# Value and gate projections by seven block products, with later modulation tiles, in a two-block transformer kernel

**Profiler page.** One profiled execution on the slowest core, in us unless ns is written; L12 is line 12 of the kernel. 1 busy time (PEld: TensorE's weight loads), 2 busy tenths in 40 slices (PEclk: granted clock), 3 DMA queues, 4 the chain that ended last, 5 costly groups with the idle time before them and its releaser, 6 DMA issues.

```text
span 1597.6 us, 27109 instructions
## 1 busy us (share of the span) xinstructions
PE 1321.6 (83%) x11680; PEld 738.9 (46%) x11680; DVE 460.3 (29%) x978; ACT 281.7 (18%) x629; POOL 135.7 (8%) x290
## 2 busy tenths in 40 slices
PE   7999999999999877877877799888895666666675
PEld 4856887878553322222322288677431222212221
DVE  2266156321643222222222334553500000000001
ACT  0101225640121011101101214342211101101001
POOL 4000022000100000000000005121200000000000
PEclk9999999999999899799888999999998877878878
DMA  9899583224479999999999780301999999999997
GB/s 326 317 386 382 150 295 134 106 85 158 183 310 427 427 428 428 427 429 430 427 427 428 294 323 17 122 19 40 418 370 428 429 427 428 429 428 427 428 427 302
DMA packets 93734, 513.99 MB, mean 322 GB/s; under 512 B 10777, under 2 KB 23370, under 8 KB 69074
## 3 DMA queue, kind: packets, MB, share of 16 engines
q1 hardware_dynamic: 88546, 502.84, 77.9%
q0 software_dynamic: 3392, 9.26, 1.6%
q10 hardware_dynamic: 1712, 0.66, 0.2%
HBM read 507.84 MB, written 3.15 MB: 320 GB/s over the span
## 4 chain that ended last, share of the span: by engine, by line
PE 52%; DMA 42%; DVE 2%; issue 2%; SPq 2%; ACT 1%; DVEq 0%; POOL 0%; ACTq 0%
PE ps L1577 41%; DMA ring<-in_exp_w 19%; DMA arena<-in_w_e_down 17%; DMA ring<-in_w_e_up 5%; PE ps L2402 5%; PE ps L1682 1%; PE ps L1884 1%; DMA ring<-in_ada_w 1%; SPq L659 1%; PE ps L2163 1%; SPq L653 0%; PE ps L1835 0%; PE ps L1831 0%; SPq L677 0%; PE ps L2415 0%
## 5 line engine op out<-in xcount | busy, mean ns | idle before, releaser
L1577 PE MATMUL ps<-ring,arena 128*32 128x512 f32 (+4 forms) x1844 | 265.0, 643 | 84.4 <-DMA ring<-in_exp_w 81.1
L1577 PE MATMUL ps<-ring,hTs 128*32 128x512 f32 (+2 forms) x992 | 215.0, 637 | 42.0 <-DMA ring<-in_w_e_up 25.1
L1577 PE MATMUL ps<-hTs,ring 128*128 128x256 f32 (+1 forms) x992 | 215.2, 381 | 0.0
L1577 PEld LDWEIGHTS ps<-ring,arena 128*32 128x32 f32 (+1 forms) x1844 | 81.6, 127 | 250.2 <-issue 164.4
L1577 PEld LDWEIGHTS ps<-hTs,ring 128*128 128x128 f32 (+1 forms) x992 | 182.3, 188 | 29.8 <-issue 5.0
L1577 PEld LDWEIGHTS ps<-ring,hTs 128*32 128x32 f32 (+1 forms) x992 | 75.9, 137 | 153.2 <-issue 100.6
L1577 PE MATMUL ps<-arena,vv 128*32 128x512 f32 (+1 forms) x464 | 76.3, 782 | 85.0 <-DMA arena<-in_w_e_down 80.6
L3234 DVE COPY hTs<-ps 64x512 f32<-64x512 f32 x32 | 22.2, 693 | 255.3 <-PE ps L1577 255.3
L1577 PE MATMUL ps<-arena,hTs 128*32 128x512 f32 x480 | 93.5, 625 | 0.0
L1293 ACT COPY arena<-ps 128x512 f32<-128x512 f32 x32 | 18.8, 586 | 373.9 <-PE ps L2141 373.9
L1577 PEld LDWEIGHTS ps<-arena,vv 128*32 128x32 f32 (+1 forms) x464 | 15.4, 130 | 130.0 <-DMA arena<-in_w_e_down 89.1
(11 more groups left out here) (479 smaller groups left out, 1482.8 us busy)
## 6 DMA issues: line engine op xcount, KB each, us to landing
ring<-in_exp_w SPq DMA_DIRECT2D x89, 2048.0 KB, 21.8
arena<-in_w_e_down SPq DMA_DIRECT2D x27, 2048.0 KB, 25.9
ring<-in_w_e_gate SPq DMA_DIRECT2D x24, 2048.0 KB, 31.4
ring<-in_w_e_up SPq DMA_DIRECT2D x24, 2048.0 KB, 37.6
ring<-in_w_in SPq DMA_DIRECT2D x20, 2048.0 KB, 15.6
ring<-in_ada_w SPq DMA_DIRECT2D x8, 2048.0 KB, 15.8
arena<-in_w_e_up SPq DMA_DIRECT2D x8, 2048.0 KB, 34.7
arena<-in_w_e_gate SPq DMA_DIRECT2D x8, 2048.0 KB, 33.0
```

The lines of the kernel that those rows point to most:

```text
L1577: return nc.tensor.matmul(o, lhsT, rhs, start=start, stop=stop)
```

**Starting point.**

- median of 3 runs: 1600.8 us (1596.6 to 1601.75)
- the profiled execution: 1599.52 us, span 1597.6 us
- TensorE, busy: 1321.6 us (83%)
- VectorE, ScalarE, GpSimd, busy: 460.3, 281.7, 135.7 us
- HBM, over the span: 320 GB/s
- chain that ended last, by engine: PE 52%, DMA 42%, DVE 2%

**Reference program.**

```python
c_act = jax.nn.silu(c)
mod = c_act @ ada_w[l] + ada_b[l]                 # 1024 x 6144
sh1, sc1, g1, sh2, sc2, g2 = jnp.split(mod, 6, axis=-1)
h = _layer_norm(x) * (1 + sc1[:, None]) + sh1[:, None]
proj = h @ w_in[l] + b_in[l]                      # 256 x 1024 by 1024 x 8728
(hq, hf, hi, hg, nq, kc, vc, ks, vs, kw, vw, ngate, mg_h, mg_n) = jnp.split(proj, split_idx, axis=-1)
# hi: value, hg: gate; inside _hgrn2:
f = lb + (1 - lb) * jax.nn.sigmoid(f_raw)
log_f = jnp.log(f)
k = 1 - f
```

**Modification.** The four value and gate tiles are each multiplied as a 2 x 2 block product with seven products in place of eight (tokens halved, the inner dimension halved, the columns halved; each product is 4 matmuls of 256 columns). GpSimd forms the sums and differences of the activations and, in place, of the weights; VectorE combines the seven results and adds the bias. No modulation tile stands among the value and gate tiles any more: four of them come later, up to the tile of `kvw`, and the last three are summed within their own ring slots. The fold is in two parts, `adasum` (five tiles) after `kvc`, and `adasum2` (three) after the small gate product. The scaling of the forget gate moves from VectorE to ScalarE.

```diff
-UNUSED = 5
+UNUSED = 4
@@ PLAN1
-("v", 4), ("g", 4), ("unused", UNUSED), ("nq", 4), ("adasum", 1), ("kvc", 2), ("ks", 1), ("vs", 2), ("kw", 1), ("vw", 2), ("gateT", 1), ("part", 2)
+("v", 8), ("g", 8), ("unused", UNUSED), ("nq", 4), ("kvc", 2), ("adasum", 1), ("ks", 1), ("vs", 2), ("kw", 1), ("vw", 2), ("gateT", 1), ("adasum2", 1), ("part", 2)
@@ the list w
-                if n == 2:
+                for _ in range(0 if name in ("v", "g") else 2 if c == 4608 else 1):
                     w.append(("ada", kxn(A["ada_w"], 512 * late_ada), (8, 512), None))
                     late_ada += 1
@@ tile_read
             if n in ada_tiles:
-                eng.wait_ge(S("ada_summed"), ada_tiles.index(n) + 2)
+                if ada_tiles.index(n) < 5:
+                    eng.wait_ge(S("ada_summed"), ada_tiles.index(n) + 2)
+                else:
+                    is_full(eng, J("adasum2"))
...
-        ada_parts = [arena(4 + 3 * (i // 4))[:, 512 * (i % 4):512 * (i % 4) + 512] for i in range(8)]
+        ada_parts = [arena(4)[:, 512 * i:512 * i + 512] for i in range(4)]
+        ada_parts += [arena(7)[:, 0:512]] + [slot(n, (8, 512))[:, 0, :] for n in ada_tiles[5:8]]
@@ GpSimd
+            summed_up(HS_[0], hT[:, 0:4, P:T], hT[:, 4:8, P:T], ALU.add)
...
+            for m, name in enumerate(("v", "v", "g", "g")):
...
+                summed_up(WT3, wt[:, 4:8, hi], wt[:, 0:4, hi], ALU.subtract)
+                summed_up(wt[:, 0:4, hi], wt[:, 0:4, hi], wt[:, 0:4, lo], ALU.subtract)
...
+                summed_up(WT2, wt[:, 4:8, hi], wt[:, 0:4, hi], ALU.subtract)
...
+                summed_up(row[:, hi], row[:, hi], row[:, lo], ALU.subtract)
...
+                summed_up(wt[:, 4:8, lo], WT2, wt[:, 4:8, lo], ALU.subtract)
@@ ScalarE
+            for h in range(HEADS):
+                ins = nc.scalar.activation(F[:, h, :], F[:, h, :], ACT.Identity, bias=lb[:, h:h + 1],
+                                           scale=omlb[:, h:h + 1])
@@ TensorE
-                    for t in range(TT):
-                        ins, j = token_half(name, 2 * i + t, slot(n, (8, 512)), 0, 512, hT, t)
-                        fills(ins, j)
+            def seventh(j, half, src, wt):
+                for k in range(4):
+                    ins = mm(bank(j)[:, 256 * half:256 * half + 256], src[:, k, :], wt[:, k, :], k == 0, k == 3)
+                return ins
...
+                seventh(j, 0, hT[:, 0:4, 0:P], wt[:, 0:4, lo])
+                fills(seventh(j, 1, hT[:, 4:8, 0:P], wt[:, 4:8, lo]), j)
...
+                pe.wait_ge(S("sums_ready"), 5 + 5 * m)
+                fills(seventh(j, 1, HS_[2], WT3), j)
...
             n = tile("kvc")
             for c in range(2):
                 chunk_pair("kvc", c, slot(n, (8, 512)), 256 * c, hT)
+            fold_ada("adasum", [(i, slice(0, P)) for i in range(5)])
...
             fills(ins, j)
+            fold_ada("adasum2", ((5, slice(0, 64)), (5, slice(64, P)), (6, slice(0, P)), (7, slice(0, P))))
             for i in range(2):
                 n = tile("cw1")
@@ VectorE
-            for h in range(HEADS):
-                ins = ts(F[:, h, :], F[:, h, :], omlb[:, h:h + 1], lb[:, h:h + 1], ALU.mult, ALU.add)
-            say(ins, "forget_in")
-            ada_tile(2)
...
             for name, dst in (("v", V), ("g", G)):
                 for i in range(2):
-                    rows_added(name, i, lambda t: dst[:, t, i * 512:i * 512 + 512], lambda t: (name, 2 * i + t))
-                    ada_tile({"v": 3, "g": 5}[name] + i)
+                    rows_combined({"v": 0, "g": 2}[name] + i, name, i, dst)
...
+            ada_tile(2)
...
+            ada_tile(3)
+            ada_tile(4)
```

More of the change, by code:

```diff
@@ L118 @@
 N_VEC = 23
-PLAN1 = [("hT", 2), ("mod", 1), ("modc", 1), ("q", 4), ("hTb", 2), ("vec", 1), ("rel", 3), ("f", 4), ("v", 4), ("g", 4), ("unused", UNUSED), ("nq", 4), ("adasum", 1),
-         ("kvc", 2), ("ks", 1), ("vs", 2), ("kw", 1), ("vw", 2), ("gateT", 1), ("part", 2), ("KT", 4), ("gate", 1), ("hid", 2), ("att", 4),
+PLAN1 = [("hT", 2), ("mod", 1), ("modc", 1), ("q", 4), ("hTb", 2), ("vec", 1), ("rel", 3), ("f", 4), ("v", 8), ("g", 8), ("unused", UNUSED), ("nq", 4), ("kvc", 2), ("adasum", 1), ("ks", 1), ("vs", 2), ("kw", 1), ("vw", 2), ("gateT", 1), ("adasum2", 1), ("part", 2), ("KT", 4), ("gate", 1), ("hid", 2), ("att", 4),
          ("kcmp", 1), ("vcmp", 1), ("hg", 3 * HEADS + 4), ("OHT", 3),
@@ L290, in last_job @@
                 return J({"gate": "gateT", "cw1": "part"}[name], i)
-            if name in ("q", "f", "v", "g", "nq", "kvc", "br", "wout2"):
+            if name in ("v", "g"):
+                return J(name, 4 * i + 3)
+            if name in ("q", "f", "nq", "kvc", "br", "wout2"):
                 return J({"wout2": "y2"}.get(name, name), 2 * i + 1)
@@ L330, in build @@
         V, G = v3(arena(5), TT), v3(arena(6), TT)
+        HS_ = [v3(arena(8)[:, 512 * i:512 * i + 512], 4) for i in range(4)]
+        WT2, WT3 = v3(arena(2)[:, 0:1024], 4), v3(arena(2)[:, 1024:2048], 4)
         NQ = v3(arena(8), HEADS)
@@ L886, in _, with summed_up @@
             load(relrow.rearrange("h (r i) n -> (h r) i n", i=8), relsb.unsqueeze(1).to_broadcast([P, 8, 2 * T]), "rel_stored")
+            def summed_up(dst, a, b, op):
+                nc.gpsimd.tensor_tensor(dst, a, b, op).then_inc(S("sums_ready"), 1)
+            for j in range(4):
+                is_out(pool, jH(j))
+            summed_up(HS_[0], hT[:, 0:4, P:T], hT[:, 4:8, P:T], ALU.add)
+            pool.wait_ge(S("sums_ready"), 1)
+            summed_up(HS_[1], HS_[0], hT[:, 0:4, 0:P], ALU.subtract)
+            summed_up(HS_[2], hT[:, 0:4, 0:P], hT[:, 0:4, P:T], ALU.subtract)
+            pool.wait_ge(S("sums_ready"), 2)
+            summed_up(HS_[3], hT[:, 4:8, 0:P], HS_[1], ALU.subtract)
+            lo, hi = slice(0, 256), slice(256, 512)
+            for m, name in enumerate(("v", "v", "g", "g")):
+                n, i = [n for n, t in enumerate(w) if t[0] == name][m % 2], m % 2
+                wt, row = slot(n, (8, 512)), brow[:, m % 3 * 512:m % 3 * 512 + 512]
+                before = (("v", 0), ("v", 4), ("g", 0))[m - 1] if m else None
+                pool.wait_ge(loaded[n % RING], load_count(n))
+                if before:
+                    is_full(pool, J(before[0], before[1] + 1))
+                summed_up(WT3, wt[:, 4:8, hi], wt[:, 0:4, hi], ALU.subtract)
+                summed_up(wt[:, 0:4, hi], wt[:, 0:4, hi], wt[:, 0:4, lo], ALU.subtract)
+                pool.wait_ge(S("sums_ready"), 6 + 5 * m)
+                if before:
+                    is_full(pool, J(before[0], before[1] + 2))
+                summed_up(WT2, wt[:, 4:8, hi], wt[:, 0:4, hi], ALU.subtract)
+                pool.wait_ge(bloaded[m % 3], 16 * (m // 3 + 1))
+                summed_up(row[:, hi], row[:, hi], row[:, lo], ALU.subtract)
+                pool.wait_ge(S("sums_ready"), 7 + 5 * m)
+                is_full(pool, J(name, 4 * i))
+                summed_up(wt[:, 4:8, lo], WT2, wt[:, 4:8, lo], ALU.subtract)
             pool.wait_ge(S("rel_stored"), 16)
@@ L906, in heads_root @@
                 rsqrt(st[:, 150 + 4 * i:154 + 4 * i], st[:, 150 + 4 * i:154 + 4 * i])
-            all_out(pool, "v", 4)
+            all_out(pool, "v", 8)
             is_out(pool, J("vs", 1))
@@ L1088, in _ @@
             act.wait_ge(S("c_loaded"), 16)
-            nc.scalar.activation(ccol[:, 0:8], ccol[:, 0:8], ACT.Silu).then_inc(S("c_silu"), 1)
+            nc.scalar.activation(ccol[:, 0:8], ccol[:, 0:8], ACT.Silu).then_inc(S("c_loaded"), 1)
             def parts(j, dst, i):
@@ L1128, in _ @@
                 chunks("f", j, F, ACT.Sigmoid, 8)
+            act.wait_ge(S("ada_summed"), 1)
+            for j in range(4):
+                is_out(act, J("f", j))
+            for h in range(HEADS):
+                ins = nc.scalar.activation(F[:, h, :], F[:, h, :], ACT.Identity, bias=lb[:, h:h + 1],
+                                           scale=omlb[:, h:h + 1])
+            ins.then_inc(S("forget_out"), 1)
             for i in range(4):
-                is_out(act, J("g", i))
+                is_out(act, J("g", 4 * (i // 2) + 3))
                 gi = G[:, i % 2, (i // 2) * 512:(i // 2) * 512 + 512]
@@ L1133, in _ @@
             ins.then_inc(S("gates_ready"), 1)
-            act.wait_ge(S("forget_in"), 2)
+            act.wait_ge(S("forget_out"), 2)
             nc.scalar.activation(L[:], F[:], ACT.Ln).then_inc(S("forget_out"), 1)
@@ L1140, in _ @@
                 chunks("kvc", j, kvc, ACT.Identity, 40)
-            act.wait_ge(S("forget_in"), 3)
+            act.wait_ge(S("forget_in"), 2)
             is_full(act, J("adasum"))
@@ L1725, in _ @@
                     chunk_pair("f", 2 * i + c, slot(n, (8, 512)), 256 * c, hT)
-            for name in ("v", "g"):
-                for i in range(2):
-                    n = tile(name)
-                    for t in range(TT):
-                        ins, j = token_half(name, 2 * i + t, slot(n, (8, 512)), 0, 512, hT, t)
```

(80 more changed lines are left out.)

**Predicted.** The prediction took TensorE to bound the stretch from 58 to 217 us; -5.8 (products) + 1 (fold) + 12.7 (wait) gave about +8 us, most reaching the end: 1609 us, range 1602 to 1616, chance of slower 0.80.

**Effect.** The edit cost 0.97% of the run time.

| | before | with the change |
|---|---|---|
| median | 1601.1 us (6 runs, 1596.6 to 1601.75) | 1615.5 us (6 runs, 1614.68 to 1618.95) |
| ratio | 1 | 1.0097 (95% interval 1.0088 to 1.0107) |
| span of the profiled execution | 1597.6 us | 1615.9 us |

The change is slower by about 1.0%, 14.1 to 17.1 us by the interval. The medians are 14.4 us apart, and the ratio alone makes 15.5 us. That is the forecast direction, but nearly twice the forecast 8 us and at the upper end of the forecast range. The spans of the two profiled executions differ by more, 18.3 us, as the one with the change was slower than the median and the one before was faster.

A forecast was written before the change was run, and what follows sets the result against it.

The forecast's parts named there:

- That the stretch is TensorE's, so that time counts in full there: From 58 to 217 us the chain of waits runs through TensorE's products almost alone, so saved or lost time counts fully.
- The rival: Expert stretch: its transfers do not hang on this one and swallow the wait; products' saving remains, 1595 us; chance faster 0.09.
- That seven products save 5.8 us: Value and gate products on TensorE: 224 records of 256 columns take 49.3 us instead of 55.1 us, 5.8 us less.
- That GpSimd stays ahead: Value and gate tiles: GpSimd's sums take about 10.4 us a tile, against 12.3 us of products.
- That one more fold product costs about 1 us: Fold of the modulation sums: one more fold product, and its turn, add about 1 us.
- That the second weight is there 13 to 15.9 us after the fold and then needs half the products, so that 11 to 14 us are lost: Compression weights after adasum2: their products' 3.7 us become 15 to 18 us, with nothing else for TensorE to do.
- The mechanism: The first compression weight takes the sixth modulation tile's slot, so its load starts only after adasum2; the second queues behind it.
- the term for the wait: TensorE's wait for the two compression weights after adasum2, entered in the sum as +12.7 us.

**Why the prediction had the direction right and the size wrong.**

The main cause: in the changed kernel TensorE stands still for the two compression weights. The sixth modulation tile is summed in its own ring slot, the slot is free only after the second fold of these sums (`adasum2`), the first compression weight takes that slot, and TensorE wants it right after that fold. From the end of the fold to the end of the weights' products 22.4 us pass (209.8 to 232.2 us), where the products took 3.6 us before: 18.8 us lost, nearly all of it the transfers of the two weights, 2 MB each. With that one sum moved to free SBUF, and nothing else, the kernel took 1596.2 us instead of 1615.5 us.

**That the stretch is TensorE's, so that time counts in full there: right.** The key transposes, which follow the weights' products, start 14.8 us later, the first head of the recurrence 15.2 us later (244.7 against 229.5 us), and the median is 14.4 us longer. The rival, that the expert stretch is paced by its own transfers and swallows the delay, didn't happen: its first weight load starts 15.2 us later (389.6 against 374.4 us), and so does its last (897.3 against 882.1 us).

**That seven products save 5.8 us: right in kind, 6.6 us in fact.** The price per record had been taken from a group of 64 records whose 14.1 us count the end of each of its two pieces in full: a piece of 32 records is listed with 7.07 us, but the next one starts 6.91 us after it. In an unbroken row 224 records take 48.35 us. With all three in-place sums moved to free SBUF and value and gate put back to eight products, so without the wait, the kernel took 1601.9 us against 1595.6 us with seven, so 6.3 us reach the end.

**That GpSimd stays ahead: right.** A sum of 1024 columns was forecast at 2.46 us from one of 256 columns, and took 2.35 to 2.44 us on average; all sums of weights took 10.3 us a tile, against 12.1 us of products, and TensorE shows no wait for one. The Trainium skill, "GPSIMD Engine Reference", section "Elementwise — side-by-side cycle accounting", has 4497 ns for 2048 columns of fp32 on GpSimd. Half of it, 2.25 us, is an estimate for 1024 columns; the trace agrees, with 4 to 8% more.

**That one more fold product costs about 1 us: too small.** The second fold, of three sums, takes 2.0 us by itself (207.77 to 209.8 us), and the first one, of five, takes 1.9 us, as did the one fold of eight before. So splitting it added a whole second fold, 2.0 us; in these three the number of sums did not set the time.

**That the second weight is there 13 to 15.9 us after the fold and then needs half the products, so that 11 to 14 us are lost: this step failed.** It was there after 18.8 us (209.83 to 228.62), and 18.8 us were lost. The mechanism was right, and the term for the wait was too small: 12.7 us in the sum, 18.8 us measured. From the upper end, 14 us, three shares lead there. The landing of 15.9 us counts from the second load's own issue, which comes 1.34 us after the first one's, as in the kernel before (1.35 us); the prediction counted it from the fold: 1.4 us. The landing took 17.4 us: 1.5 us; why it took longer stays open, as the same load in the same place landed after 16.1 us in the run in which idle products filled the waits. And the last half of the products ran at a granted clock of 0.50, in 3.6 us instead of 1.85 us: 1.7 us. (The first half was slow too, 3.4 us, but it was done 5.2 us before the second weight came.) The lower end of 13 us had no row behind it. In all six traces the pair needed 17.2 to 18.7 us from the first issue to the second landing, so the row to go by was the pair's, not one load's: with the 17.3 us of the kernel before (169.58 to 186.8 us) the loss would have been put at about 15.5 us, by an estimate.

How slow the transfers are shows in windows of four microseconds: while the two weights come in, the queues move 291 to 304 GB/s, and 387 GB/s once the next tiles do. The 4.2 MB of the two at about 295 GB/s are 14.2 us. The compression weights arrive in runs of 512 bytes (128 columns of fp32), the next tiles in runs of 2 KB; that the length of the runs makes the difference was not tested alone.

By measured terms, up to the first head of the recurrence: 0.5 (the products began later, 87.23 against 86.76 us) - 6.6 (products) + 2.0 (second fold) + 18.8 (wait and slow products) + 0.4 (transposes at the lower clock) = 15.1 us. The trace has 15.2 us there; between the medians 14.4 us were measured, and 15.5 us by the ratio. In the profiled executions the distance is 14.7 us when the first expert weight of the second block is loaded (1016.75 against 1002.09 us) and 18.3 us at the end; executions of the kernel before alone lie between 1596.6 and 1603.6 us, so these last few microseconds are not put down to the change.

The forecast sum was -5.8 + 1 + 12.7 = 8 us. The direction came out because the mechanism, the slot, was right. That the products and the fold did not add to the miss is luck: 0.8 us too little saved and 1.0 us too little charged nearly cancel. The size missed because the wait was priced by the time of one load from its own issue, without its turn in the queue and without what TensorE loses after the wait.

**What to carry to other kernels.**

To sum in place in a ring slot saves SBUF, but it moves the release of the slot from the last reader of the tile to the last reader of the sum; look up which load takes that slot next, and when its user needs it. When a load moves behind the work just ahead of its user, its price is the whole time from the first issue to the last landing of what is queued together, read from the trace, and the first products after the wait at half the clock. The saving in products was real here, 6.3 us, and was hidden under the loss of one slot: free that slot before judging the products.

**What was not expected of the hardware.**

TensorE's granted clock was 1.00 up to the second fold and fell to 0.50 after it had been idle from 209.8 us on. It was 0.50 while the first half of the compression products ran, back at 1.00 from 224 to 226 us, when TensorE already waited for the second weight, and 0.50 again from 227 to 233 us, through the second half. So the clock rose just behind the work between the two waits and fell again before the second half began. When idle products filled both waits it stayed at 1.00. The Trainium skill, "TensorE: Matmul & The Clock Gate", section "Part 1: The HAM clock gate", says that "activity releases the throttle"; these two traces agree. At 0.50 half of the products took 3.4 to 3.6 us instead of 1.9 us.

The compression weights moved at three quarters of the rate of the other weight tiles (295 against 387 GB/s) though each load has 2 MB. The Trainium skill, "DMA: Bandwidth & Descriptors", section "Specifications", names 512 bytes as the smallest transfer for line rate; here loads in runs of just that length stayed below the rate of the others, and the measurement decides. No run changed the length of the runs alone.
